# Query latents in fp32r with split weights, later loading of two w_gate slabs, and squares summed by DVE, in an 8-core hybrid encoder kernel

## The chip, the cores and the metric

The kernel runs on the 8 NeuronCores of one Trainium2 chip. Every core executes the same program on its own data; there is no communication between them. The metric is the device time in microseconds of the slowest core. The engines are called PE (TensorE matmul), PEld (its weight load), DVE (VectorE), ACT (ScalarE), POOL (GpSimd) and SP (SyncE, which issues nearly all DMAs).

## The reference

One pre-norm layer with two branches, then a final norm (batch 1, 1024 tokens, width 1024):

```
h = rmsnorm(x, norm_in_g);  z = h @ w_in            # split: q_lat 256, kv_lat 128, k_rope 32, g_mla 512, x_rnn 512, g_rnn 512
q = rmsnorm(q_lat) @ w_q_b -> 8 heads (64 + 32 rotary);  k, v from rmsnorm(kv_lat) @ w_kv_b, k_rope shared by the heads
y_mla = softmax(q k^T / sqrt(96), chunk-causal) v
xr = causal conv of width 4 over x_rnn;  r, i = sigmoid gates of xr (8 blocks of 64)
a = exp(-8 r softplus(-lru));  h_t = a_t h_(t-1) + sqrt(1 - a_t^2) * i_t * xr_t
y = [rmsnorm(y_mla) * silu(g_mla), rmsnorm(h) * silu(g_rnn)];  out = rmsnorm(x + y @ w_out, final_g)
```

All data is float32.

## The kernel before

Each core owns 128 tokens and gets their whole past, shifted so that its own tokens are the last 128 of 1024. Channels lie on partitions. `h_h` and `h_l` are the high and low parts of `x * norm gain`, stored as fp32r: products that matter are made of three fp32r passes (high by high, high by low, low by high). What is multiplied as plain float32 is recorded as two PE instructions for each matmul of the program.

The program is written by hand, engine by engine, with semaphores: each engine executes its own list in order, so the lists are the order of the work. The stages around the change are these.

- x part of the projection (`x_early`, `x_late`, L360): four channel tiles c of x_rnn. Tiles 0 and 1 are summed slab by slab (k = 0..7) as the input arrives, tiles 2 and 3 after that. ACT makes `h_h` (`input_hi`) and the squares of x, DVE makes `h_l` (`input_lo`) and adds the squares (`add_squares`).
- the norm's scale: PE's `sum_squares` (L412) reduces the squares over partitions with eight 128x1 float32 matmuls against ones / 1024; DVE's `root_argument` (L972) adds epsilon; POOL raises it to -1/2 (L1258); PE's `spread_rstd` (L420) transposes it into a row over all partitions, ACT copies that to `rstd_bc` (L843), and DVE's `normalise_x(c)` (L978) scales tile c by it.
- softplus of the decay parameter: DVE's `softplus_start` and `softplus_end`. The latter is 18 instructions of 128x4 or 128x8 elements (L939 to L951), nearly all of which wait for the one before through the semaphore `dve_own`.
- convolution: ACT's `first_tap(c)` (L725), then three dependent DVE instructions in `convolve(c)` (L985 twice, L986), whose two tensor inputs `xpad` and `xr` lie both in SBUF. PE's `rnn_gates(c)` (L447) waits for `conv_done`. On PE `rnn_gates(0)` stands after the first two slabs of tile 3, and all of PE's later work is queued behind it.
- own query latents: PE's `query_latents` (L456) multiplies `h_own` (the sum of `h_h` and `h_l` of the own tokens, made by DVE at L1096) by `w_ql` in float32, eight matmuls of 256 columns. ACT squares the result (`square_queries`, L751), POOL makes the scale `r_q` (`latent_scale`), DVE applies it (L1107), PE transposes (`transpose_query_latents`, L483), ACT copies to `qlT` (`copy_query_latents`, L763), and PE's `queries` (L493) uses it.
- the other latents: `kv_latents(t)` (L477) for eight token tiles, with `wl` already split in high and low side by side: ACT copies the high part (L734), POOL subtracts it for the low part (L1260). DVE's `sum_latents(t)` (L993) adds the two halves out of PSUM.
- own gates (`own_gates`, L512): float32, `w_gate` of eight slabs.

On POOL, the list in this stretch is: split of the last columns of `w_x` (L1255, eight times, with the power L1258 after the fourth), low part of `wl` (L1260), two tiny instructions on the norm's scale (L1262, L1263), then `latent_scale` for the query. On ACT it is: copy of `rstd_bc`, `first_tap(0)`, `(1)`, `(2)`, `gate_tanhs(0)`, `decays(0)`, `first_tap(3)`, `square_queries`, `gate_tanhs(1)` (L741, L745), `decays(1)`, `square_latents(0)`, `(1)`, `copy_query_latents`. SP issues the loads in the order in which they are written and waits in between for `x_ready` (before `w_q`), `g_half_done` and `g_ready` (before the two halves of `w_out`).

The order on PE after the x part begins:

```
rnn_gates(0)
x_late(3, range(LEAD, KD))
query_latents()
rnn_gates(1)
kv_latents(0)
kv_latents(1)
transpose_query_latents()
kv_latents(2)
kv_latents(3)
rnn_gates(2)
queries()
```

## Time and profile before

| what | us |
|---|---|
| median of 3 runs | 164.67 |
| lowest and highest of them | 163.57 and 165.39 |
| the profiled execution, its own time | 163.1 |
| its span on the slowest core (core 7) | 161.3 |
| shortest span of the other cores | 158.1 |

The profiled execution's time is 1.8 us more than the longest span. The span runs from the first to the last instruction of a core. A busy time is the sum over an engine's instructions; where an instruction waits for something inside the engine after it was started, the wait is part of its duration. The granted clock is the share of TensorE's full clock that was passed to it. Cores 6 and 7 had a lower mean granted clock (0.964) than the others (0.989 to 0.997). Rows are of core 7 where nothing else is said.

### The profile page before, as it was taken

Reading aid. Unit: us, or ns where it says so; the run is one execution under the profiler, and the core shown is the slowest. Engines: PE = TensorE matmul, PEld = TensorE weight load, DVE = VectorE, ACT = ScalarE, POOL = GpSimd, SP = SyncE. Lnnn points to the kernel's source line nnn. Section 1 sums busy time; section 2 is a strip of 40 time slices with the busy share of each in tenths; the row PEclk is TensorE's granted clock in tenths of the full one; section 3 lists DMA queues with packets and bytes.
Section 4 is the critical chain, followed back from the end, with each engine's and each line's share of the span. In section 5 each row is a group of like instructions: output and inputs, shape, how many; then the busy total and the mean of one; then the engine's idle time right before and its main releaser. Section 6 shows DMA issues by size and latency. Waiting matters only on the chain.

```text
span 161.3 us, 2360 instructions; the slowest of 8 cores (158.1 to 161.3 us)
## 1 busy us (share of the span) xinstructions
PE 154.2 (96%) x852; PEld 124.2 (77%) x852; DVE 108.7 (67%) x173; ACT 103.9 (64%) x162; POOL 76.2 (47%) x98
## 2 busy tenths in 40 slices
PE   7999999999999999999999999999999999999950
PEld 7888888888884885995799355666889989998850
DVE  0339999812998786662327369989998685645671
ACT  3579898302501954983895999985699957953141
POOL 0377624349900002603680899050508998691210
PEclk9998888899989999899999999999999999999998
DMA  4799999899940007300000000960875300000003
GB/s 127 197 332 323 308 330 293 211 192 302 379 190 4 0 0 215 112 4 0 0 2 4 0 0 19 254 247 13 208 303 129 131 0 4 2 0 0 6 0 130
DMA packets 10236, 20.05 MB, mean 124 GB/s; under 512 B 1776, under 2 KB 5872, under 8 KB 10224
## 3 DMA queue, kind: packets, MB, share of 16 engines
q1 hardware_dynamic: 10080, 19.87, 39.9%
q8 instruction: 7, 0.11, 0.3%
q10 hardware_dynamic: 144, 0.03, 0.2%
q14 instruction: 5, 0.04, 0.1%
HBM read 19.37 MB, written 0.52 MB: 123 GB/s over the span
## 4 chain that ended last, share of the span: by engine, by line
PE 90%; DMA 4%; issue 2%; ACT 1%; SPq 0%; DVE 0%; POOLq 0%; POOL 0%; ACTq 0%
PE ps L360 29%; PE ps L477 11%; PE ps L561 9%; PE ps L512 9%; PE ps L588 7%; PE ps L640 5%; PE ps L447 5%; PE ps L573 4%; DMA x_raw<-xT 4%; PE ps L456 2%; PE ps L493 2%; PE ps L412 1%; PE ps L607 1%; PE ps L525 1%; PE ps L620 1%
## 5 line engine op out<-in xcount | busy, mean ns | idle before, releaser
L360 PE MATMUL ps<-h_h,wx_h 128*128 128x512 f32 x64 | 20.1, 415 | 0.3 <-ACT h_h L706 0.3
L360 PE MATMUL ps<-h_h,wx_l 128*128 128x512 f32 x64 | 19.8, 411 | 0.0
L360 PE MATMUL ps<-h_l,wx_h 128*128 128x512 f32 x64 | 19.1, 410 | 0.0
L477 PE MATMUL ps<-wl,h_h 128*128 128x320 f32 x64 | 18.3, 360 | 0.0
L1039 DVE TENSOR_TENSOR ptl<-ps,pth 128x256 fp32r<-128x256 f32 x32 | 12.0, 418 | 7.1 <-ACT pth L799 7.1
L360 PEld LDWEIGHTS ps<-h_h,wx_h 128*128 128x128 f32 x64 | 12.6, 202 | 3.9 <-issue 0.8
L360 PEld LDWEIGHTS ps<-h_h,wx_l 128*128 128x128 f32 x64 | 12.9, 202 | 2.7
L360 PEld LDWEIGHTS ps<-h_l,wx_h 128*128 128x128 f32 x64 | 12.8, 201 | 2.6
L512 PE MATMUL ps<-w_gate,h_own 128*128 128x512 f32 x32 | 14.5, 595 | 0.0
L477 PE MATMUL ps<-wl,h_l 128*128 128x160 f32 x64 | 14.3, 244 | 0.0
L959 DVE SCALAR_TENSOR_TENSOR h_l<-x_raw,par,h_h 128x1024 fp32r<-128x1024 f32 (+1 forms) x9 | 11.6, 1292 | 2.6 <-ACT squares L708 2.6
L477 PEld LDWEIGHTS ps<-wl,h_h 128*128 128x128 f32 x64 | 12.2, 194 | 1.3 <-issue 1.2
L725 ACT ACTIVATE xr<-xpad,par 128x1024 f32<-128x1024 f32 x4 | 4.9, 1241 | 12.5 <-DVE xpad L978 12.5
L799 ACT ACTIVATE pth<-ps 128x512 fp32r<-128x512 f32 x16 | 9.6, 600 | 5.1 <-PE ps L573 5.1
L1247 POOL TENSOR_TENSOR wo_l<-w_out,wo_h 128x1024 fp32r<-128x1024 f32 x4 | 9.5, 2391 | 7.0 <-ACT wo_h L817 7.0
L706 ACT ACTIVATE h_h<-x_raw,par 128x1024 fp32r<-128x1024 f32 (+1 forms) x10 | 9.8, 977 | 4.6 <-DMA x_raw<-xT 4.5
L477 PEld LDWEIGHTS ps<-wl,h_l 128*128 128x128 f32 x64 | 12.2, 196 | 0.2 <-issue 0.2
L985 DVE SCALAR_TENSOR_TENSOR xr<-xpad,par,xr 128x1024 f32<-128x1024 f32 x8 | 10.3, 1283 | 2.8 <-ACT xr L725 2.6
L1033 DVE TENSOR_REDUCE nmax<-ps 128x1 f32<-128x1024 f32 x8 | 9.8, 1219 | 1.9 <-PE ps L561 1.9
L512 PEld LDWEIGHTS ps<-w_gate,h_own 128*128 128x128 f32 x32 | 5.8, 190 | 6.6 <-issue 6.6
L1298 POOL TENSOR_TENSOR wo_l<-w_out,wo_h 128x1024 fp32r<-128x1024 f32 x4 | 9.5, 2410 | 1.9 <-ACT wo_h L823 1.8
L792 ACT ACTIVATE probs<-ps,nmax 128x1024 f32<-128x1024 f32 x8 | 8.9, 1116 | 1.8 <-DVE nmax L1033 1.7
(200 smaller groups left out, 392.5 us busy)
## 6 DMA issues: line engine op xcount, KB each, us to landing
w_gate<-w_gate SPq DMA_DIRECT2D x2, 2048.0 KB, 14.2
w_out<-w_out SPq DMA_DIRECT2D x2, 2048.0 KB, 10.1
x_raw<-xT SPq DMA_DIRECT2D x6, 512.0 KB, 9.5
x_raw<-xT SPq DMA_DIRECT2D x4, 256.0 KB, 6.0
w_ql<-w_ql SPq DMA_DIRECT2D x1, 1024.0 KB, 14.1
wx_raw<-w_x SPq DMA_DIRECT2D x7, 128.0 KB, 9.1
wq<-w_q SPq DMA_DIRECT2D x1, 768.0 KB, 5.9
wl_raw<-w_lat SPq DMA_DIRECT2D x1, 640.0 KB, 16.2
```

The lines of the kernel that those rows point to most:

```text
L360: mm = pe.matmul(ps[:, b + half, :], l[:, k, P * c:P * c + P], r[:, k, HALF * half:HALF * half + HALF], start=(first and n == 0), stop=last)
L477: mm = pe.matmul(ps[:, kv_bank(t), 0:n], l, r, start=(k == 0 and i == 0), stop=(k == KD - 1 and i == 1))
L512: mm = pe.matmul(ps[:, 4 + half, :], h_own[:, k, :], w_gate[:, k, HALF * half:HALF * half + HALF], start=(k == 0), stop=(k == KD - 1))
L561: mm = pe.matmul(ps[:, b + half, :], l, r[:, HALF * half:HALF * half + HALF], start=(i == 0), stop=(i == 3))
L588: mm = pe.matmul(ps[:, 4, 0:2 * P], l[:, j, :], r[:, c], start=(j == 0 and m == 0), stop=(j == NT - 1 and m == 2))
L706: act.activation(h_h[:, k, c], x_raw[:, k, c], ACT.Copy, scale=column("g_in", k)).then_inc(h_hi, 1)
L799: act.activation(pth[v % 3][:, :], ps[:, 2 + v % 2, :], ACT.Copy).then_inc(pt_hi, 1)
L959: dve.scalar_tensor_tensor(h_l[:, k, c], x_raw[:, k, c], column("g_in", k), f32(h_h[:, k, c]), ALU.mult, ALU.subtract).then_inc(h_lo, 1)
L985: after(dve.scalar_tensor_tensor(y, xpad[c][:, k:k + SEQ], column("conv_w", k * NC + c), y, ALU.mult, ALU.add))
L1033: dve.tensor_reduce(nmax[:, n:n + 1], pair(score_bank(n)), AX.X, ALU.max, negate=True).then_inc(max_ready, 1)
L1039: dve.tensor_tensor(ptl[v % 3][:, c], ps[:, 2 + v % 2, c], f32(pth[v % 3][:, c]), ALU.subtract).then_inc(pt_lo, 1)
L1247: pool.tensor_tensor(wo_l[:, c, :], w_out[:, c, :], f32(wo_h[NC + c][:, :]), ALU.subtract).then_inc(wo_lo, 1)
```

## The change

- `query_latents` takes `h_h` and `h_l` instead of `h_own`, and `w_ql` as two fp32r halves side by side. For each slab it makes one matmul of 512 columns (high by high and low weights) and one of 256 columns (low by high weights). ACT makes the high weights (`query_weights_hi`, after `first_tap(0)`), POOL the low weights (after the two tiny instructions on the scale). The two halves of the result are added by a new DVE instruction after `convolve(3)`; `square_queries` and the scaling read that sum.
- `w_ql` now takes 16 KB a partition, which covers the places of two slabs of `w_gate`. Slabs 0 to 5 of `w_gate` are loaded early into places 2 to 7, and slabs 6 and 7 into places 0 and 1 once `query_latents` is done (`q_ready`). `own_gates` goes by places.
- `sum_squares` transposes the eight 128x128 blocks of squares (float32) into two PSUM banks; `root_argument` reduces them with one DVE instruction over 1024 elements, then multiplies by 1/1024 and adds epsilon. `root_argument` now stands before `softplus_end` on DVE.
- `spread_rstd` stands one slab of tile 2 later on PE. `transpose_query_latents` stands after `kv_latents(2)`.
- PE waits for `h_own` in `own_gates`, no longer in `query_latents`.

```diff
-        load(w_ql[:, :, :], a["w_ql"].rearrange("k p n -> p k n"), ql_in)
+        load(wql_raw[:, :, QR:], a["w_ql"].rearrange("k p n -> p k n"), ql_in)
...
-        for i in range(2):
-            load(w_gate[:, 4 * i:4 * i + 4, :], a["w_gate"][4 * i:4 * i + 4].rearrange("k p n -> p k n"), gate_in[i])
+        for i, ks in enumerate((slice(0, 2), slice(2, KD - 2))):
+            load(w_gate[:, ks.start + 2:ks.stop + 2, :], a["w_gate"][ks].rearrange("k p n -> p k n"), gate_in[i])
...
+        sync.wait_ge(q_ready, 1)
+        load(w_gate[:, 0:2, :], a["w_gate"][KD - 2:KD].rearrange("k p n -> p k n"), gate_in[2])
...
             pe.wait_ge(xsq_added, KD - 1)
+            pe.wait_ge(const_in, 16)
             for t in range(NT):
-                mm = pe.matmul(ps[:, 6, t:t + 1], squares[:, P * t:P * t + P], ones[:, 0:1], start=True, stop=True)
+                mm = pe.transpose(ps[:, 6 + t // 4, P * (t % 4):P * (t % 4) + P], squares[:, P * t:P * t + P], ident)
...
-            pe.wait_ge(ql_in, 16)
-            pe.wait_ge(hown_ready, 1)
+            pe.wait_ge(wql_lo, 1)
             pe.wait_ge(normed, 3)
             for k in range(KD):
-                mm = pe.matmul(ps[:, 4, 0:QR], h_own[:, k, :], w_ql[:, k, :], start=(k == 0), stop=(k == KD - 1))
+                wide, narrow = (h_h[:, k, OWN], w_ql[:, k, :], 2 * QR), (h_l[:, k, OWN], w_ql[:, k, 0:QR], QR)
+                for i, (l, r, n) in enumerate((wide, narrow) if k < KD - 1 else (narrow, wide)):
+                    mm = pe.matmul(ps[:, 4, 0:n], l, r, start=(k == 0 and i == 0), stop=(k == KD - 1 and i == 1))
...
+        def query_weights_hi():
+            act.wait_ge(ql_in, 16)
+            act.activation(w_ql[:, :, 0:QR], wql_raw[:, :, QR:], ACT.Copy).then_inc(wql_hi, 1)
...
         def square_queries():
-            act.wait_ge(q_ready, 1)
-            act.activation(unused_sq[:, :], ps[:, 4, 0:QR], ACT.Square, accum_out=ssq_q[:, :]).then_inc(qsq_done, 1)
+            act.wait_ge(q_summed, 1)
+            act.activation(unused_sq[:, :], ql[:, :], ACT.Square, accum_out=ssq_q[:, :]).then_inc(qsq_done, 1)
...
-            dve.tensor_scalar(rstd_x[:, :], ps[:, 6, 0:NT], EPS, None, ALU.add).then_inc(ssq_copied, 1)
+            after(dve.tensor_reduce(rstd_x[:, :], pair(6).rearrange("p (t n) -> p t n", n=P), AX.X, ALU.add))
+            dve.tensor_scalar(rstd_x[:, :], rstd_x[:, :], 1.0 / D, EPS, ALU.mult, ALU.add).then_inc(ssq_copied, 1)
...
+        root_argument()
         softplus_end()
-        root_argument()
...
         convolve(3)
+        dve.wait_ge(q_ready, 1)
+        dve.tensor_reduce(ql[:, :], ps[:, 4, :].rearrange("p (two e) -> p e two", two=2), AX.X, ALU.add).then_inc(q_summed, 1)
         sum_latents(0)
         dve.wait_ge(rq_ready, 1)
-        dve.tensor_scalar(ql[:, :], ps[:, 4, 0:QR], r_q[:, :], None, ALU.mult).then_inc(ql_ready, 1)
+        dve.tensor_scalar(ql[:, :], ql[:, :], r_q[:, :], None, ALU.mult).then_inc(ql_ready, 1)
...
+        pool.wait_ge(wql_hi, 1)
+        pool.tensor_tensor(w_ql[:, :, QR:], wql_raw[:, :, QR:], f32(w_ql[:, :, 0:QR]), ALU.subtract).then_inc(wql_lo, 1)
         pool.wait_ge(rstdx_ready, 3)
         pool.wait_ge(qsq_done, 1)
```

The order of instructions on DVE between the input and the first normalisation, before (`sp` is softplus' small tile; L972 is `root_argument`, L978 `normalise_x(0)`; a number at a tile's name is a buffer's):

```order
L941 TENSOR_TENSOR sp<-sp 128x4 [waits dve_own]
L942 TENSOR_TENSOR sp<-sp 128x4 [waits dve_own]
L943 TENSOR_SCALAR sp<-sp 128x4 [waits dve_own]
L945 SCALAR_TENSOR_TENSOR sp<-sp 128x4 [waits dve_own] x7
L946 SCALAR_TENSOR_TENSOR sp<-sp 128x4 [waits dve_own]
L947 TENSOR_SCALAR sp<-sp 128x4 [waits dve_own]
L948 SCALAR_TENSOR_TENSOR sp<-sp 128x4 [waits dve_own]
L949 TENSOR_SCALAR sp_62<-sp 128x4 [waits dve_own]
L950 TENSOR_SCALAR half_bias<-par 128x8
L951 TENSOR_SCALAR sp_63<-sp 128x4
L972 TENSOR_SCALAR rstd_x<-ps 128x8 [waits ssq_ready]
L978 TENSOR_TENSOR xpad_132<-ps,rstd_bc 128x1024 [waits bc_copied,x_ready]
```

The same place on DVE in the changed kernel:

```order
L986 TENSOR_REDUCE rstd_x<-ps 128x8 [waits ssq_ready]
L987 TENSOR_SCALAR rstd_x<-rstd_x 128x8 [waits dve_own]
L953 TENSOR_SCALAR sp<-sp 128x4 [waits sp_exp]
L954 RECIPROCAL sp<-sp 128x4 [waits dve_own]
L955 TENSOR_TENSOR sp<-sp 128x4 [waits dve_own]
L956 TENSOR_TENSOR sp<-sp 128x4 [waits dve_own]
L957 TENSOR_SCALAR sp<-sp 128x4 [waits dve_own]
L959 SCALAR_TENSOR_TENSOR sp<-sp 128x4 [waits dve_own] x7
L960 SCALAR_TENSOR_TENSOR sp<-sp 128x4 [waits dve_own]
L961 TENSOR_SCALAR sp<-sp 128x4 [waits dve_own]
L962 SCALAR_TENSOR_TENSOR sp<-sp 128x4 [waits dve_own]
```

The reduction and the scaling now stand ahead of all of softplus, whose last three instructions and then `normalise_x(0)` follow.

POOL's list from the power of the norm's scale on, before (`wx_l` and `wl` are low parts of weights, L1207 is the first instruction of the query's scale):

```order
L1258 TENSOR_TENSOR rstd_x<-rstd_x,minus_half 128x8 [waits ssq_copied]
L1255 TENSOR_TENSOR wx_l<-wx_raw,wx_h 128x256 [waits wx_rest_hi] x4
L1260 TENSOR_TENSOR wl<-wl_raw,wl 128x8x160 [waits wl_hi]
L1262 TENSOR_SCALAR half_rstd<-rstd_x 128x1 [waits rstdx_ready]
L1263 TENSOR_TENSOR rstd_x_sq<-rstd_x 128x8
L1207 TENSOR_TENSOR rstd_60<-rstd_x_sq,ssq_q 128x1 [waits qsq_done,rstdx_ready]
```

And in the changed kernel:

```order
L1275 TENSOR_TENSOR rstd_x<-rstd_x,minus_half 128x8 [waits ssq_copied]
L1272 TENSOR_TENSOR wx_l<-wx_raw,wx_h 128x256 [waits wx_rest_hi] x4
L1277 TENSOR_TENSOR wl<-wl_raw,wl 128x8x160 [waits wl_hi]
L1279 TENSOR_SCALAR half_rstd<-rstd_x 128x1 [waits rstdx_ready]
L1280 TENSOR_TENSOR rstd_x_sq<-rstd_x 128x8
L1282 TENSOR_TENSOR w_ql<-wql_raw,w_ql 128x8x256 [waits wql_hi]
L1224 TENSOR_TENSOR rstd_60<-rstd_x_sq,ssq_q 128x1 [waits qsq_done,rstdx_ready]
```

One instruction of 8 by 256 elements a partition, with two SBUF inputs, is new.

ACT's list around it, before (`xr` are the first taps, `ra` the gates' tanh):

```order
L843 ACTIVATE rstd_bc<-ps 128x512 [waits bc_ready] x2
L725 ACTIVATE xr_148<-xpad_132,par 128x1024 [waits normed]
L725 ACTIVATE xr_149<-xpad_133,par 128x1024 [waits normed]
L725 ACTIVATE xr_150<-xpad_134,par 128x1024 [waits normed]
L741 ACTIVATE ra_98<-ps,half_bias 128x1024 [waits gate_ready,sp_ready]
```

And in the changed kernel:

```order
L856 ACTIVATE rstd_bc<-ps 128x512 [waits bc_ready] x2
L734 ACTIVATE xr_149<-xpad_133,par 128x1024 [waits normed]
L743 ACTIVATE w_ql<-wql_raw 128x8x256 [waits ql_in]
L734 ACTIVATE xr_150<-xpad_134,par 128x1024 [waits normed]
L734 ACTIVATE xr_151<-xpad_135,par 128x1024 [waits normed]
L754 ACTIVATE ra_98<-ps,half_bias 128x1024 [waits gate_ready,sp_ready]
```

The copy of the query weights stands between the first two taps, so POOL's new instruction can start only behind `normalise_x(0)` and `first_tap(0)`.

## Rows read from the trace of the kernel before

**Rows 1.** The page's busy shares, and the view of cores.

```profile
PE 154.2 (96%) x852; PEld 124.2 (77%) x852; DVE 108.7 (67%) x173; ACT 103.9 (64%) x162; POOL 76.2 (47%) x98
...
core 7: 161.3 us, clock 0.964
```

**Rows 2.** The chain that ended last, pieces: start us, us, what.

```profile
32.72 1.68 PE ps L412 x16
...
37.72 0.87 PE ps L420 x8
...
48.69 2.06 PE ps L447 x16
50.75 8.40 PE ps L360 x36
59.15 3.46 PE ps L456 x16
...
75.65 2.78 PE ps L493 x8
```

**Rows 3.** Waits of PE on core 0: us, times, longest.

```profile
PE ps L483 <- DVE ql L1107: 0.7, 1, 0.7
```

**Rows 4.** DVE in order of time: start us, us, instruction, [idle before].

```profile
29.13 0.69 DVE L939 TENSOR_SCALAR sp<-sp 128x4 f32<-128x4 f32 x1
...
30.68 1.34 DVE L945 SCALAR_TENSOR_TENSOR sp<-sp 128x4 f32<-128x4 f32 x7
...
39.39 2.36 DVE L978 TENSOR_TENSOR xpad<-ps,rstd_bc 128x1024 f32<-128x1024 f32 x2 [4.78 <-ACT rstd_bc L843]
41.66 1.49 DVE L1096 TENSOR_TENSOR h_own<-h_h,h_l 128x1024 f32<-128x1024 f32 x1
43.07 2.59 DVE L985 SCALAR_TENSOR_TENSOR xr<-xpad,par,xr 128x1024 f32<-128x1024 f32 x2
...
65.00 1.28 DVE L986 SCALAR_TENSOR_TENSOR xr<-xpad,par,xr 128x1024 f32<-128x1024 f32 x1
```

**Rows 5.** POOL in order of time.

```profile
27.40 2.40 POOL L1255 TENSOR_TENSOR wx_l<-wx_raw,wx_h 128x256 fp32r<-128x256 f32 x2
34.68 1.67 POOL L1258 TENSOR_TENSOR rstd_x<-rstd_x,minus_half 128x8 f32<-128x8 f32 x1 [4.88 <-DVE rstd_x L972]
36.32 2.82 POOL L1255 TENSOR_TENSOR wx_l<-wx_raw,wx_h 128x256 fp32r<-128x256 f32 x4
39.09 2.97 POOL L1260 TENSOR_TENSOR wl<-wl_raw,wl 128x1280 fp32r<-128x1280 f32 x1
42.02 1.18 POOL L1262 TENSOR_SCALAR half_rstd<-rstd_x 128x1 f32<-128x1 f32 x1
```

**Rows 6.** POOL and DVE where both work on SBUF, in order of time.

```profile
97.83 3.36 POOL L1242 TENSOR_TENSOR xr<-mh,xr 128x1024 f32<-128x1024 f32 x1
...
100.01 3.33 DVE L1017 TENSOR_TENSOR_SCAN mh<-ra,xr 128x1024 f32<-128x1024 f32 x1
...
108.25 4.46 DVE L1017 TENSOR_TENSOR_SCAN mh<-ra,xr 128x1024 f32<-128x1024 f32 x2
```

**Rows 7.** The page's groups: a DVE reduction of 1024 elements from PSUM.

```profile
L1033 DVE TENSOR_REDUCE nmax<-ps 128x1 f32<-128x1024 f32 x8 | 9.8, 1219 | 1.9 <-PE ps L561 1.9
```

**Rows 8.** ACT in order of time.

```profile
30.77 1.27 ACT L734 ACTIVATE wl<-wl_raw 128x1280 fp32r<-128x1280 f32 x1 [2.25 <-DMA wl_raw<-w_lat]
...
62.64 0.38 ACT L751 ACTIVATE unused_sq<-ps 128x256 f32<-128x256 f32 x1 [0.31 <-PE ps L456]
...
64.77 1.12 ACT L741 ACTIVATE ra<-ps,half_bias 128x1024 f32<-128x1024 f32 x1 [1.66 <-PE ps L447]
...
71.04 0.61 ACT L763 ACTIVATE qlT<-ps,par 128x128 f32<-128x128 f32 x2
```

**Rows 9.** Core 0 after PE's last work: length, five engines, PEclk, DMA, GB/s.

```profile
157.00:159.00 2.00, 0.00 (x0) 0.00 (x0) 0.00 (x0) 0.00 (x0) 0.00 (x0) 0.50 0.48 193
```

**Rows 10.** DMA issues of the page: KB each, median us to landing.

```profile
w_gate<-w_gate SPq DMA_DIRECT2D x2, 2048.0 KB, 14.2
```

More of the change, by code:

```diff
@@ L190, in build @@
     E = region(40)
-    w_ql, w_gate = packed(E, E + 40 * KB, ("w_ql", [P, KD, QR], F32), ("w_gate", [P, KD, 2 * RNN], F32))
+    w_ql, = packed(E, E + 16 * KB, ("w_ql", [P, KD, 2 * QR], F32R))
+    wql_raw = at("wql_raw", [P, KD, 2 * QR], E)
+    w_gate = at("w_gate", [P, KD, 2 * RNN], E + 8 * KB)
     zkv, ql, qlT = packed(E, E + 8 * KB, ("zkv", [P, NT, LAT], F32), ("ql", [P, QR], F32), ("qlT", [P, 2, P], F32))
@@ L241, in build @@
     wx_rest_in = [sem(f"wx_rest_in{i}") for i in range(3)]
-    gate_in = [sem(f"gate_in{i}") for i in range(2)]
+    gate_in = [sem(f"gate_in{i}") for i in range(3)]
     wout_in = [sem(f"wout_in{i}") for i in range(2)]
@@ L254, in build @@
         "x_ready", "tapped", "conv_done", "gate_ready", "tanh_done", "ix_done"))
+    wql_hi, wql_lo, q_summed = sem("wql_hi"), sem("wql_lo"), sem("q_summed")
     inverted, half_scanned, mean_ready = sem("inverted"), sem("half_scanned"), sem("mean_ready")
@@ L506, in own_gates @@
             if first == 0:
+                pe.wait_ge(hown_ready, 1)
                 pe.wait_ge(qlT_ready, 1)
                 pe.wait_ge(kv_summed, NT)
-            for k in range(first, last):
-                pe.wait_ge(gate_in[k // 4], 16)
+            for place in range(first, last):
+                k = (place - 2) % KD
+                pe.wait_ge(gate_in[(2, 0, 1, 1)[place // 2]], 16)
                 for half in range(2):
-                    mm = pe.matmul(ps[:, 4 + half, :], h_own[:, k, :], w_gate[:, k, HALF * half:HALF * half + HALF],
-                                   start=(k == 0), stop=(k == KD - 1))
-                if k == KD // 2 - 1:
+                    mm = pe.matmul(ps[:, 4 + half, :], h_own[:, k, :], w_gate[:, place, HALF * half:HALF * half + HALF],
+                                   start=(place == 0), stop=(place == KD - 1))
+                if place == KD // 2 - 1:
                     mm.then_inc(g_half_done, 1)
@@ L646, in _ @@
         x_early()
-        x_late(2, range(AHEAD, AHEAD + 1))
+        x_late(2, range(AHEAD, AHEAD + 2))
         spread_rstd()
-        x_late(2, range(AHEAD + 1, KD))
+        x_late(2, range(AHEAD + 2, KD))
         x_late(3, range(LEAD))
@@ L656, in _ @@
         kv_latents(1)
+        kv_latents(2)
         transpose_query_latents()
-        kv_latents(2)
         kv_latents(3)
@@ L844, in _ @@
         first_tap(0)
+        query_weights_hi()
         first_tap(1)
```

## The prediction

> **What bounds the kernel now.** I read the clock and span of each core first: core 7 ends last, at 161.3 us [rows 1]. Its profiled execution took 163.1 us, 1.8 more than the span. Then the page's busy shares and the chain that ended last: PE is busy for 96% of the span, and the chain is one PE piece after another [rows 1, 2]. So a microsecond of PE work saved is a microsecond gained, if PE is not made to wait, and a wait of PE is lost in full. Next come the lists in order of time of DVE, POOL and ACT between 26 and 77 us, for everything that PE's `rnn_gates(0)` waits for. The point to see there: DVE starts `convolve(0)` at 43.07 and needs three instructions of 1.28, so it is done at 46.95, and PE arrives at 48.69 [rows 2, 4]. The cover is 1.7 us. Last, the places where POOL and DVE work on SBUF at the same time, because the change puts work of both there.
>
> What they show: POOL's and DVE's instructions exclude each other when both read SBUF and DVE's has two SBUF tensors or is a scaling from SBUF to SBUF. POOL's L1242 ends at 101.19; the scan that DVE started at 100.01 took 3.33, while its two fellows took 4.46 together. Taken off from 103.34, one scan of 2.2 leaves 101.1: it began when POOL ended [rows 6]. It holds for tiny instructions as well: L939, 128x4 elements, started at 29.13 and took 0.69, up to 29.82, and POOL's L1255 ended at 29.80; the seven L945 of the same size had a pitch of 0.19 [rows 4, 5]. And they take turns: POOL's L1260 ended at 42.06, then `h_own` ran (41.66 to 43.15), and POOL's one-element L1262, started at 42.02, needed 1.18 because it came behind `h_own`; the first step of `convolve(0)` followed at 43.07 [rows 4, 5]. Whoever waits gets the next turn, and a turn lasts a whole instruction. Reductions and products out of PSUM are not held.
>
> **The change part by part**, for core 7 in the profiled execution.
>
> *PE work.* The squares took 1.68 (32.72 to 34.40). Eight transposes of 128x128 cost 0.87, as those of `spread_rstd` do [rows 2], so they end at 33.6: 0.81 saved. The query latents took 3.46. Now there are eight pairs of 512 and 256 fp32r columns. The remaining x_late work has 36 matmuls of 512 columns in 8.40 [rows 2], 0.233 each. The lower bound for a pair is 1.5 of these by columns, 0.35; the upper is two of them, 0.47. The eight give 2.8 to 3.7; I take 2.85, the end to which the columns point, which saves 0.6. On core 0 PE also waited 0.7 for the scaled query latents [rows 3], and the later transpose is put against that; core 7 has no such wait, so I count nothing for it. If that were all, the change would bring about 1.4 us.
>
> *DVE's and POOL's new order.* Before, softplus ran from 29.13, mostly while POOL had nothing to do, and `normalise_x(0)` at 39.39 waited for ACT alone [rows 4]. Now the reduction comes first and waits for PE. It starts at 33.6 and takes 1.22 (rows of that size from PSUM [rows 7]), the scaling another 0.2: 35.05. Then POOL starts its power (1.67 [rows 5]), to 36.8, and goes on without a pause with four L1255 (2.82) and L1260 (2.97), while DVE has 18 tiny instructions, each of which can only ask when the one before has finished. During the power two pass (one is in front of it, the reciprocal has a single input); the third waits. From then on one passes per POOL instruction: the third after the power, four more after the four L1255, the eighth after L1260, at 36.8 + 2.8 + 2.95 + 0.2 = 42.75, two beside the two short ones, at 43.0. Eight are left, at 0.19 and the last three closer: 44.4. `normalise_x(0)` starts at 44.4 instead of 39.39, 5.0 later. ACT's copy of the scale is no longer what it waits for: `spread_rstd` moves from 37.72 by -0.81 and by the one slab before it (six matmuls, 1.4), to 38.3, and is hidden.
>
> No row shows a DVE instruction held by a power. If it is not held, seven more pass during the power, and the end is 43.2, so this cost is 3.8 to 5.0; every other long POOL instruction in these rows holds, and I take 5.0. By the Trainium skill's page "SBUF — State Buffer", section "SBUF: two separate sides", the pair of ports that DVE and GpSimd share is given to one instruction for its whole length; by that the power holds too, and the sum would be by the upper end.
>
> *The split of the query weights.* `normalise_x(0)` and `(1)` take 2.27 (39.39 to 41.66), `h_own` 1.1 when POOL doesn't hold it, so `convolve(0)` starts at 47.8 and its first step ends at 49.1. On ACT, `first_tap(0)` begins behind the first normalisation, at 45.6, and is put at the 1.27 of the copy of 1280 elements; the copy of 2048 takes 1.27 x 2048 / 1280 = 2.03 [rows 8]: 48.9. So POOL's new instruction asks while DVE is in that first step. It lasts 2.97 x 2048 / 1280 = 4.75 [rows 5] and gets the next turn, 49.1 to 53.85; the second step of `convolve(0)` waits for that long, and the third ends at 56.4. Were the copy over 2.5 us later, it would hit `convolve(1)` instead: a cost at the same place in DVE's list, so the sum below would stay.
>
> *PE's wait.* PE reaches `rnn_gates(0)` at 48.69 - 0.8 = 47.9, and `convolve(0)` is done at 56.4. It waits 8.5 us. The savings above lie within that wait.
>
> *What follows.* `convolve(0)` is 56.4 - 46.95 = 9.45 late. All of DVE's next work (`convolve(1)`, `normalise_x(2)`, `convolve(2)`, the first gates with ACT, `normalise_x(3)`, `convolve(3)`) is a chain of DVE and ACT that moves by the same 9.45: `convolve(3)` ended at 66.28 [rows 4], now at 75.7. PE needs from 56.4 the gates (2.06) and 8.40 of tile 3 [rows 2], to 66.9, before `normalise_x(3)` asks for it at about 69.3. The new addition of the query halves (512 columns, half of the 1.22) ends at 76.3; ACT, which is held back at `square_queries` until then, squares to 76.95 (0.38 [rows 8], and 0.2 estimated for reading the sum out) and only now begins `gate_tanhs(1)`. From there to the end of the copy to `qlT` was 64.77 to 71.65, 6.88 [rows 8]: 83.85, and the fourth latents' sum, behind the same exponentials on DVE, 84.2. PE's `queries` needs both and started at 75.65 [rows 2]: 8.55 later than before. Its own work from the query latents to there took 16.5 (59.15 to 75.65 [rows 2]), now 0.6 less: from 66.9 it gets there at 82.8. So it waits 1.4 more, at the query's transpose or here, and in this slack a lower clock after the long pause is lost: without work the granted clock of core 0 fell to 0.50, 1.2 of 2.4 GHz [rows 9].
>
> The later loading of two w_gate slabs costs nothing: they are asked for at about 70, land within 14.2 even at the old size [rows 10], and `own_gates` comes after four more latent tiles behind `queries`. After `queries` ACT and DVE move with PE, and I count no change.
>
> *The sum.* 161.3 + 8.55 = 169.85 of span, 171.65 of time against 163.1 for the same execution. The median of the runs shown is 164.67, 1.57 over it. Where that excess lies in PE's pace between 34 and 84 us, it is now hidden behind DVE; I take half of it, and predict 172.4.
>
> **Rivals.**
>
> *One of the two blocks is missing.* If softplus gets through at its old pace, `normalise_x(0)` starts at 40 and POOL's split falls on the last step of `convolve(0)`, done at 52.4; PE waits 4.5, and the chain behind is 4 us shorter than forecast: 167.6 to 168.4. If instead the split costs DVE nothing, the sum is 171.65 - 4.75 = 166.9 to 168. For it: I placed each turn to within some tenths from one execution. Against it: both kinds of holding stand in rows, for large and for tiny instructions.
>
> *No holding, the PE work decides.* It is one mechanism: DVE gets softplus and `convolve(0)` done by the time PE arrives, 47.9. Its place is DVE's list between 35 and 48 us, and it decides from the point where POOL's work in there (L1255, L1260, the split) no longer takes turns with DVE. Then 1.4 are gained: 161.7 against the profiled 163.1, and 163.3 against the median, 0.9% faster. Against it speak the rows on L939 and the scan.
>
> *The split lands later and holds twice, or the restart costs more.* If the low clock outlasts the slack by 2 us, or the waits push ACT's later tanh and copies behind PE by as much, it is 174 to 177. Nothing in the rows asks for more than that.
>
> **How the numbers follow.** The forecast has 0.72, with 170.0 to 175.5 as its own range (the power not holding takes 1.25 off; the full excess and the restart add up to 3). One block missing has 0.13, no holding 0.11, the dearer case 0.04. The range from 166.8 to 175.8 takes in the first two and leaves out the third and most of the last. About 1% is what a measurement of this kernel can tell from no change. No holding gives 0.9% at the centre, so its 0.11 falls to both sides: faster 0.06, within 1% 0.05; all else is slower, 0.89.
>
> **What would show it.** Right: in the changed profile PE waits some 8 us at `rnn_gates(0)`, for DVE; softplus' instructions stretch from 35 to about 44, several with durations of a POOL instruction; the second step of `convolve(0)` takes about 6 us beside POOL's split of 4.75; PE waits again at the query's transpose and at `queries`. Wrong: softplus done by 39 us, or `convolve(0)` with three steps of 1.28, or no wait of PE there. The savings should show whatever the sum is: 0.87 for eight transposes, about 2.85 for the query latents.

## The result, and the profile after

The changed kernel took 171.10 us, median of 5 runs (170.74 to 171.48), against 164.67 us of the kernel before, measured beside it (163.57 to 165.39). The ratio is 1.045, with a 95% interval of 1.0345 to 1.0555: slower. All ratios here are to the kernel before on the same chip, and they leave out executions in which the cores of one die ran slower than the others, which occur with several versions, the kernel before among them, so that 1.045 is not 171.10 / 164.67 = 1.039 and some versions below have few times. On another chip, where the kernel before took 161.2, the changed kernel took 167.92 us, 1.0405 (1.0372 to 1.0438). On the first chip cores 6 and 7 end last with either kernel; the second has no such pair, so its ratio is the cleaner one.

The execution that the profile shows took 171.47 us, with a span of 169.7 on core 6. The view of cores, and the page's busy shares and shares of the chain that ended last:

```profile
core 0: 166.0 us, clock 0.962
...
core 6: 169.7 us, clock 0.937
```

```profile
PE 154.2 (91%) x844; PEld 122.9 (72%) x844; DVE 118.8 (70%) x175; ACT 105.4 (62%) x163; POOL 76.7 (45%) x99
...
PE 78%; DVE 12%; DMA 3%; issue 2%; ACT 1%; SPq 0%; POOLq 0%; POOL 0%; ACTq 0%
```

PE is busy for the same 154.2 us as before, but in a longer span: 91% instead of 96% [rows 1]. The chain is no longer PE alone. PE's longest wait (us in total, times, longest):

```profile
PE ps L453 <- DVE xr L1001: 7.2, 1, 7.2
```

L453 is `rnn_gates`, L1001 the last step of `convolve`. The pieces of the chain on core 6 (start us, us, what), whose fellows of before are in [rows 2]:

```profile
32.33 0.92 PE ps L418 x8
...
36.59 0.60 DVE sp L959
...
39.30 2.88 DVE sp L962
...
45.96 1.21 DVE xr L1000
...
47.19 5.42 DVE xr L1000
...
54.06 3.69 PE ps L453 x16
57.75 8.86 PE ps L365 x36
66.62 3.11 PE ps L463 x16
...
83.07 2.78 PE ps L500 x8
```

Between the squares (L418) and `rnn_gates(0)` at 54.06 the chain runs through DVE. `queries` (L500) start at 83.07, where core 7 before had 75.65 [rows 2]. DVE and POOL of core 6 in that stretch, in order of time (compare [rows 4, 5]):

```profile
33.27 1.22 DVE L986 TENSOR_REDUCE rstd_x<-ps 128x8 f32<-128x1024 f32 x1 [4.43 <-PE ps L418]
...
35.61 2.26 DVE L959 SCALAR_TENSOR_TENSOR sp<-sp 128x4 f32<-128x4 f32 x7
37.91 0.65 DVE L960 SCALAR_TENSOR_TENSOR sp<-sp 128x4 f32<-128x4 f32 x1
38.59 0.67 DVE L961 TENSOR_SCALAR sp<-sp 128x4 f32<-128x4 f32 x1
39.30 2.87 DVE L962 SCALAR_TENSOR_TENSOR sp<-sp 128x4 f32<-128x4 f32 x1
...
42.48 2.34 DVE L993 TENSOR_TENSOR xpad<-ps,rstd_bc 128x1024 f32<-128x1024 f32 x2
44.75 1.21 DVE L1111 TENSOR_TENSOR h_own<-h_h,h_l 128x1024 f32<-128x1024 f32 x1
45.88 6.71 DVE L1000 SCALAR_TENSOR_TENSOR xr<-xpad,par,xr 128x1024 f32<-128x1024 f32 x2
```

```profile
34.78 1.67 POOL L1275 TENSOR_TENSOR rstd_x<-rstd_x,minus_half 128x8 f32<-128x8 f32 x1 [5.35 <-DVE rstd_x L987]
36.41 2.83 POOL L1272 TENSOR_TENSOR wx_l<-wx_raw,wx_h 128x256 fp32r<-128x256 f32 x4
39.20 2.96 POOL L1277 TENSOR_TENSOR wl<-wl_raw,wl 128x1280 fp32r<-128x1280 f32 x1
...
46.87 4.65 POOL L1282 TENSOR_TENSOR w_ql<-wql_raw,w_ql 128x2048 fp32r<-128x2048 f32 x1 [4.39 <-ACT w_ql L743]
```

Put the two lists side by side. The prediction says that POOL and DVE take turns: when both want SBUF, one instruction of the one runs, then one of the other. A softplus step of 128x4 elements takes 0.17; L960 and L961 took 0.65 and 0.67, as long as one L1272, and L962 took 2.87, until L1277 ended at 42.16. The second step of `convolve(0)` began at 47.19 and ended at 52.61, 1.09 behind POOL's split (51.52), about a step's own length. So each of these DVE steps paid one whole instruction of POOL. But L959 began at 35.61 while POOL's power L1275 ran until 36.45, and the first five of its seven steps went through at 0.2 each (in the chain the first long one is the sixth, at 36.59): the power did not hold them.

What follows PE's wait is its clock. The view of windows, core 6 (length; PE, PEld, DVE, ACT, POOL busy; granted clock; DMA):

```profile
44.00:47.00 3.00, 2.87 (x13) 2.06 (x11) 3.00 (x3) 3.00 (x3) 0.14 (x1) 1.00 0.00 0
...
54.00:58.00 4.00, 3.94 (x17) 1.20 (x18) 3.93 (x4) 0.00 (x0) 0.00 (x0) 0.50 0.01 4
58.00:62.00 4.00, 4.00 (x17) 3.25 (x17) 2.65 (x3) 3.06 (x3) 0.00 (x0) 0.91 0.00 0
```

After the pause the first four microseconds of work were granted a clock of 0.50, 1.2 of 2.4 GHz: `rnn_gates(0)` took 3.69 instead of 2.06, and the 36 matmuls behind it 8.86 instead of 8.40 [rows 2].

Cores start at different times and end their first stage at different times, so I compare versions in three stretches, read from PE's list in order of time on each core: from the end of the squares (the last instruction of `sum_squares`) to the start of `rnn_gates(0)`, from there to the first matmul of `queries`, and from there to the end of the span. Lowest and highest of the eight cores, in us:

| kernel | ratio | squares to rnn_gates(0) | to queries | to the end |
|---|---|---|---|---|
| before | 1 | 13.7–14.2 | 26.9–27.1 | 85.7–86.0 |
| after | 1.045 | 20.8 | 27.5–29.1 | 85.7–86.7 |
| after, second chip | 1.0405 | 20.8–20.9 | 27.5–28.3 | 85.7–86.0 |
| e4 order alone (on before) | 1.009 | 15.5–15.6 | 27.0–27.1 | 85.7–86.0 |
| e8 squares alone (on before) | 1.015 | 15.4–18.7 | 26.1–27.1 | 85.7–86.0 |
| e9 query part alone | 1.031 | 18.2–18.6 | 27.5–28.2 | 85.7–85.9 |
| e1 after, softplus first | 1.041 | 20.1–20.7 | 27.5–28.2 | 85.7–86.0 |
| e2 after, split in eight | 1.028 | 17.4 | 28.7 | 85.7–86.0 |
| e3b after, split left out | 1.030 | 16.7 | 29.3–30.2 | 85.7–86.0 |
| e6c both | 1.011 | 15.9–16.5 | 27.5–27.6 | 85.7–86.1 |
| e7c | 1.007 | 16.2–17.0 | 25.5 (27.1 on core 7) | 85.8–86.0 |
| e7d | – | 14.9–15.8 | 25.5 | 85.8–86.1 |
| e7f | 0.983 | 13.5–14.0 | 25.5 | 85.8–86.0 |

The squares themselves, 0.8 us shorter with the transposes, lie ahead of the first stretch. Most of the loss lies in the first stretch: 6.8 us. Only cores 6 and 7 of the first chip lost 0.9 in the last one; core 6 was granted 0.92 to 0.98 there, in stretches of 10 us between 100 and 130, while PE had no pause. What lowered it is not known; the second chip does not show it.

### The profile page after: what moved, and what is told of

Its sections match the earlier page's. It is cut to its first block, busy times and chain, and to the rows that moved or that the text cites. A ratio compares the mean times of both kernels' runs of the same rounds, so it can differ in the third digit from the quotient of the medians.

```text
span 169.7 us, 2351 instructions; the slowest of 8 cores (164.8 to 169.7 us)
## 1 busy us (share of the span) xinstructions
PE 154.2 (91%) x844; PEld 122.9 (72%) x844; DVE 118.8 (70%) x175; ACT 105.4 (62%) x163; POOL 76.7 (45%) x99
## 4 chain that ended last, share of the span: by engine, by line
PE 78%; DVE 12%; DMA 3%; issue 2%; ACT 1%; SPq 0%; POOLq 0%; POOL 0%; ACTq 0%
PE ps L365 20%; PE ps L484 10%; PE ps L570 9%; PE ps L521 9%; PE ps L597 7%; PE ps L453 6%; PE ps L649 5%; PE ps L582 4%; DVE xr L1000 4%; DMA x_raw<-xT 3%; PE ps L463 2%; DVE sp L962 2%; PE ps L500 2%; DVE xpad L993 1%; DVE sp L959 1%
## 5 line engine op out<-in xcount | busy, mean ns | idle before, releaser
L453 PE MATMUL ps<-xr,gw 64*64 64x512 f32 x64 | 9.9, 745 | 7.2 <-DVE xr L1001 7.2
L1000 DVE SCALAR_TENSOR_TENSOR xr<-xpad,par,xr 128x1024 f32<-128x1024 f32 x8 | 14.4, 1797 | 2.8 <-ACT xr L734 2.6
L521 PE MATMUL ps<-w_gate,h_own 128*128 128x512 f32 x32 | 15.1, 615 | 0.0
L1264 POOL TENSOR_TENSOR wo_l<-w_out,wo_h 128x1024 fp32r<-128x1024 f32 x4 | 9.5, 2399 | 7.6 <-ACT wo_h L830 7.6
## 6 DMA issues: line engine op xcount, KB each, us to landing
wql_raw<-w_ql SPq DMA_DIRECT2D x1, 1024.0 KB, 14.9
```

The lines of the kernel that those rows point to most:

```text
L453: mm = pe.matmul(ps[col:col + 64, 2 * g + half, :], gw[rows, c, col:col + 64], xr[c][rows, HALF * half:HALF * half + HALF], start=True, st ...
L521: mm = pe.matmul(ps[:, 4 + half, :], h_own[:, k, :], w_gate[:, place, HALF * half:HALF * half + HALF], start=(place == 0), stop=(place == ...
L1000: after(dve.scalar_tensor_tensor(y, xpad[c][:, k:k + SEQ], column("conv_w", k * NC + c), y, ALU.mult, ALU.add))
```

## The experiments

**Again, on a second chip.** The changed kernel, unaltered.

> The changed kernel itself, once more, beside the other three of this group. Theory (the cause lies in each core's own order of work): rnn_gates(0) starts 20.8 us after the end of the squares' transposes on every core, PE waits 7.2 us ahead of it, and the time is 1.035 to 1.055 of that of the kernel before. Rival (the loss hangs on two late cores of the first measurement, 6 and 7, whose granted clock was lower): the ratio is 1.02 to 1.03.

1.0405; the wait is 7.2 us and the first stretch 20.8 to 20.9 on every core. The loss is no matter of two late cores.

**e4: the new order alone**, on the kernel before.

```diff
-        softplus_end()
         root_argument()
+        softplus_end()
         normalise_x(0)
```

> The kernel before, with one edit of the change alone: root_argument ahead of softplus_end. Theory (turns): softplus's longer steps fall on GpSimd's root steps, normalise_x(0) starts near 42.4 instead of 39.4, convolve(0) ends near 49.6, PE waits 1 to 2 us at rnn_gates(0) where it waited up to 0.7, and the time is 165.3 to 166.5 us. Rival (GpSimd's power does not hold VectorE and the order costs nothing on the path, since root_argument comes earlier by as much): no change, 164.2 to 165.1 us.

162.32 us, 1.0087 (1.0071 to 1.0104): as the theory had it. PE's waits on core 0:

```profile
PE ps L447 <- DVE xr L986: 1.7, 1, 1.7
```

On this core `normalise_x(0)` comes 8.0 us after the squares' end (39.49 - 31.48), where core 7 before had 5.0. The stretch to `rnn_gates(0)` is 1.5 us longer, and the kernel by 1.4. Even with no reduction of the squares and no split, the softplus behind the root argument meets POOL's L1255 and L1260 and is paid for.

**e1: the old order, in the changed kernel.** The same two lines the other way round.

> The changed kernel with one edit undone: softplus_end stands ahead of root_argument again, as in the kernel before. Theory (turns): what delayed normalise_x(0) to 42.5 us is that the softplus now runs while GpSimd works the root's steps, and VectorE and GpSimd take turns on whole instructions; with the softplus done ahead, normalise_x(0) starts near 39.4, GpSimd's split of w_ql (4.65 us) still falls on convolve(0), which ends near 51 instead of 53.9, PE's wait at rnn_gates(0) on core 6 is near 4.2 instead of 7.2, and the time is 167 to 168.5 us. Rival 1 (what VectorE was given besides, the reduction of the squares, is the cost and the order is not): normalise_x(0) stays at 42 or later and the time within 0.5 of 171.1. Rival 2 (the order is all of it): the wait at rnn_gates(0) is gone and the time 163.5 to 164.5.

Two times, 168.01 and 167.10, 1.041 (1.0372 to 1.0448), beside 1.0405 and 1.045 for the changed kernel: the theory's gain of 2.6 to 4.1 us is not there. The time is the first rival's, but its reason does not hold. On core 6, DVE and POOL:

```profile
38.03 2.36 DVE L993 TENSOR_TENSOR xpad<-ps,rstd_bc 128x1024 f32<-128x1024 f32 x2 [3.74 <-ACT rstd_bc L856]
40.30 2.50 DVE L1111 TENSOR_TENSOR h_own<-h_h,h_l 128x1024 f32<-128x1024 f32 x1
42.73 6.90 DVE L1000 SCALAR_TENSOR_TENSOR xr<-xpad,par,xr 128x1024 f32<-128x1024 f32 x2
```

```profile
38.76 2.96 POOL L1277 TENSOR_TENSOR wl<-wl_raw,wl 128x1280 fp32r<-128x1280 f32 x1
...
44.02 4.52 POOL L1282 TENSOR_TENSOR w_ql<-wql_raw,w_ql 128x2048 fp32r<-128x2048 f32 x1
```

`normalise_x(0)` comes 7.2 us after the squares' end (38.03 - 30.83) instead of 9.25 (42.48 - 33.23), so that part of the expectation held. But POOL's L1277, which had held the softplus, now holds `h_own` (2.50 instead of 1.21), and the split falls on `convolve(0)` as before. Of the 2.05 gained 0.6 are left at `rnn_gates(0)`. PE's wait there is 5.7, 1.5 less, but PE now also waits at `spread_rstd`: 0.8 on this core, 0.6 to 1.2 on the eight, for the reduction that stands behind the softplus again. My theory was too simple: reordering DVE alone did not remove a turn here, it handed it to the next instruction that needs one.

**e2: the split in eight instructions.**

```diff
-        pool.tensor_tensor(w_ql[:, :, QR:], wql_raw[:, :, QR:], f32(w_ql[:, :, 0:QR]), ALU.subtract).then_inc(wql_lo, 1)
+        for k in range(KD):
+            ins = pool.tensor_tensor(w_ql[:, k, QR:], wql_raw[:, k, QR:], f32(w_ql[:, k, 0:QR]), ALU.subtract)
+        ins.then_inc(wql_lo, 1)
```

> The changed kernel, with GpSimd's one subtraction of 2048 columns a partition written as eight of 256 columns. Theory (turns): VectorE waits for one instruction of GpSimd at a time, so convolve(0)'s steps wait about 0.6 us each instead of 4.2 once; convolve(0) ends near 51 instead of 53.9, PE's wait on core 6 is near 4.2 instead of 7.2, the time 167.5 to 168.5 us. Rival (what counts is GpSimd's sum of work on the data, not the length of an instruction): convolve(0) ends near 53.9 and the time stays within 0.5 of 171.1.

165.15 us, 1.0278 (1.0239 to 1.0318); PE's wait is 3.8. Core 0:

```profile
44.03 2.94 DVE L1000 SCALAR_TENSOR_TENSOR xr<-xpad,par,xr 128x1024 f32<-128x1024 f32 x2
...
48.55 3.41 DVE L1000 SCALAR_TENSOR_TENSOR xr<-xpad,par,xr 128x1024 f32<-128x1024 f32 x2
```

```profile
45.00 10.61 POOL L1283 TENSOR_TENSOR w_ql<-wql_raw,w_ql 128x256 fp32r<-128x256 f32 x8 [4.39 <-ACT w_ql L743]
```

The same work of POOL, stretched to 10.61 us, now takes a little from every step of DVE, in `convolve(0)` (2.94 for its first two) and in `convolve(1)` (3.41): beside the busy DVE a piece of POOL takes 1.70 and a step of DVE 1.63, each waiting for the other. So the length of one instruction sets what a waiting DVE pays, and the rival, POOL's sum of work, fell: PE's wait is 3.8 with the same work. The gain (some 2 us beside the second chip's 1.0405) is smaller than expected: with `convolve(1)` and what follows late as well, the second stretch became 28.7 us.

**e3b: no split by POOL.** It leaves out the subtraction of the high weights.

```diff
+        act.wait_ge(wql_hi, 1)
+        act.activation(w_ql[:, :, QR:], wql_raw[:, :, QR:], ACT.Copy).then_inc(wql_lo, 1)
         gate_tanhs(0)
...
-        pool.tensor_tensor(w_ql[:, :, QR:], wql_raw[:, :, QR:], f32(w_ql[:, :, 0:QR]), ALU.subtract).then_inc(wql_lo, 1)
```

> The changed kernel without GpSimd's split. It leaves out the subtraction of the high weights: ScalarE copies the raw query weights into the low half after first_tap(2) instead (one more instruction of some 1.9 us there). Theory (turns): convolve(0)'s steps take 1.2 to 1.3 us each, it ends near 50, PE's wait on core 6 is 2.8 to 3.2 instead of 7.2, and the time is 166.5 to 167.5 us. Rival (convolve(0) was late because of the normalisation alone, and the long step only filled a wait for something else, its taps from ScalarE for one): convolve(0) ends near 53.9 and the time stays near 171.

165.43 us, 1.0296 (1.0247 to 1.0346). PE's waits on core 3:

```profile
PE ps L453 <- DVE xr L1003: 3.1, 1, 3.1
PE ps L490 <- DVE ql L1126: 2.1, 1, 2.1
```

The wait at `rnn_gates(0)` is 3.1, in the theory's 2.8 to 3.2: the split alone is 4.1 us of the 7.2. By its ratio that is 169.5 us on the first chip's scale, 2 us above the expected range: my substitute, a copy of 1.90 on ACT just ahead of `gate_tanhs(0)`, was itself in the way of the queries: on core 3 `rnn_gates(0)` ended at 49.74, the copy ran from 53.81 to 55.70, and `gate_tanhs(0)` could begin only at 55.61. PE has a new wait at L490, the query's transpose. A stand-in needs a place as carefully chosen as the thing it stands for.

**e9: the query part alone**, without the new squares, softplus first.

```diff
-                mm = pe.transpose(ps[:, 6 + t // 4, P * (t % 4):P * (t % 4) + P], squares[:, P * t:P * t + P], ident)
+                mm = pe.matmul(ps[:, 6, t:t + 1], squares[:, P * t:P * t + P], ones[:, 0:1], start=True, stop=True)
...
-            after(dve.tensor_reduce(rstd_x[:, :], pair(6).rearrange("p (t n) -> p t n", n=P), AX.X, ALU.add))
-            dve.tensor_scalar(rstd_x[:, :], rstd_x[:, :], 1.0 / D, EPS, ALU.mult, ALU.add).then_inc(ssq_copied, 1)
+            dve.tensor_scalar(rstd_x[:, :], ps[:, 6, 0:NT], EPS, None, ALU.add).then_inc(ssq_copied, 1)
```

> The changed kernel with the squares put back as they were (16 matmuls with one column, no reduction on VectorE) and softplus_end ahead of root_argument: the query latents' part and w_gate's later slabs alone. Theory (GpSimd's split by itself holds convolve(0) for one whole instruction): rnn_gates(0) starts 18 to 18.6 us after the squares' end instead of 14.0, PE waits 4 to 4.8 us there, and the time is 1.026 to 1.034 of the kernel before. Rival (the split costs only together with the other order): 1.0 to 1.012.

166.05 us, 1.0307 (1.0275 to 1.034): as the theory had it, in the stretch (18.2 to 18.6) and the wait (4.4 to 4.9; core 0 is shown).

```profile
PE ps L452 <- DVE xr L999: 4.7, 1, 4.7
```

The split costs its turn with the old order as well.

**e8: the squares alone**, on the kernel before, softplus first (e9's lines the other way round).

> The kernel before with the first part of the change alone: the squares transposed by TensorE and summed by VectorE, softplus_end still ahead of root_argument. Theory (the squares are ready 0.85 us sooner, but VectorE is then still at softplus, so that the reduction's 1.05 us more lies on the path and TensorE's 0.85 us does not): normalise_x(0) comes about 1 us later than in the kernel before, PE waits 0.8 to 1.8 us at rnn_gates(0), where the kernel before has no wait, and the time is 1.002 to 1.008 of the kernel before. Rival (the saved 0.85 us of TensorE is a gain): 0.993 to 0.997.

163.44 us, 1.0153 (1.0113 to 1.0193): worse than either theory had it. There is no wait at `rnn_gates(0)`; PE waits earlier, on core 2:

```profile
PE ps L421 <- POOL rstd_x L1260: 3.4, 1, 3.4
```

```profile
34.99 1.22 DVE L973 TENSOR_REDUCE rstd_x<-ps 128x8 f32<-128x1024 f32 x1
```

The squares were ready at 31.76, but the reduction stood behind eighteen softplus steps and began at 34.99, so PE, which takes its instructions in order, stood 3.4 us (1.6 to 3.4 on the eight cores) at L421, `spread_rstd`, with the work of `x_late` behind it. On cores 2, 6 and 7 the granted clock then fell to between 0.50 and 0.60 in stretches of 2 us (core 2: 0.50 from 40 to 42), and their first stretch is 17.6 to 18.7, against 15.4 to 16.3 on the five cores whose clock held. So the slowest core's time contains the wait and the low clock behind it. I had put the loss at the wrong place. This is what the change's other edits are about: the reduction ahead of the softplus, and one more slab ahead of `spread_rstd`. With them PE has no wait at `spread_rstd`, but the softplus meets POOL's turns (e4).

**e6c: softplus first and no split.** It leaves out the subtraction of the high weights, as e3b does, with ACT's copy between `first_tap(1)` and `first_tap(2)`.

> The changed kernel with softplus_end ahead of root_argument and without GpSimd's split. It leaves out the subtraction of the high weights: ScalarE copies the raw query weights into the low half between first_tap(1) and first_tap(2), where it has nothing to do. Theory (the two turn-takings together are the loss, and each alone shields the other): rnn_gates(0) starts 15.5 to 16.5 us after the squares' end instead of 20.8, PE waits 0.8 to 1.8 us, at the 2.4 GHz level afterwards, and the time is 1.005 to 1.012 of the kernel before. Rival (something besides, as the wider query matmuls or the reduction of the squares, costs 2 us or more): 1.02 and above.

162.68 us, 1.011 (1.0074 to 1.0146): the theory's numbers. PE's waits on core 0:

```profile
PE ps L453 <- DVE xr L1003: 1.4, 1, 1.4
PE ps L426 <- POOL rstd_x L1277: 0.8, 1, 0.8
```

With both turn-takings gone, 3 of the 4% are gone. What is left are this wait of 1.4, e8's wait at `spread_rstd` (L426), and 1.1 and 0.6 at the query's transpose and at `queries`.

**e5: PE kept busy in the pause.**

```diff
+            if c == 0:
+                for _ in range(28):
+                    pe.matmul(ps[:, 3, :], h_h[:, 0, 0:P], h_h[:, 1, 0:HALF], start=True, stop=True)
             pe.wait_ge(conv_done, c + 1)
```

> The changed kernel with 28 matmuls of 128x512 on data at hand put ahead of PE's wait at rnn_gates(0), whose result nobody reads; they fill some 6 of the 7.2 us. Theory (the granted clock after the pause is part of the loss): rnn_gates(0) takes 1.95 us as in the kernel before instead of 3.69, from its start to the queries 27.0 to 27.3 us pass instead of 27.5 to 28.9, and the time is 0.5 to 1.5 us below the changed kernel's. Rival (as the prediction had it: the clock's loss is hidden in the wait that comes later): the time is that of the changed kernel within 0.3 us.

167.52 us, 1.0398 (1.0366 to 1.043), beside 167.92 and 1.0405 for the changed kernel on the same chip: 0.4 us less, between the two forecasts (up to 0.3, and 0.5 to 1.5) and within the noise. The clock did stay up, with `rnn_gates(0)` on core 0 from 51.74 to 53.69 in 1.95, but from its start to the queries 27.6 us pass on every core, as much as in the changed kernel (27.5 to 28.3). Windows of core 0, then PE's waits on core 7:

```profile
51.00:54.00 3.00, 2.26 (x18) 0.85 (x19) 2.96 (x3) 0.00 (x0) 0.00 (x0) 1.00 0.00 0
```

```profile
PE ps L493 <- DVE ql L1127: 1.2, 1, 1.2
PE ps L456 <- DVE xr L1004: 0.9, 1, 0.9
PE ps L503 <- DVE zkv L1011: 0.6, 1, 0.6
```

With the clock held, PE waits 1.2 at the query's transpose and 0.6 at `queries`, for the chain of DVE and ACT. My theory here (0.5 to 1.5 us to be gained) fell, and the prediction's statement, which was the rival, stands on this chip: nearly all that the low clock costs is hidden in those waits.

**e7c, e7d, e7f: keeping the saving.** e7c puts softplus first, has DVE subtract the high weights in four steps while it waits for `rstd_bc`, makes `h_own` after `gate_input(1)` and sums the query halves right after `normalise_x(3)`.

```diff
-        root_argument()
         softplus_end()
+        root_argument()
+        dve.wait_ge(wql_hi, 1)
+        for k in range(0, KD, 2):
+            ins = dve.tensor_tensor(w_ql[:, k:k + 2, QR:], wql_raw[:, k:k + 2, QR:], f32(w_ql[:, k:k + 2, 0:QR]), ALU.subtract)
+        ins.then_inc(wql_lo, 1)
```

> A version meant to keep what the change saves: softplus_end ahead of root_argument; ScalarE rounds the query weights right after the latent weights; VectorE, not GpSimd, subtracts them in four steps of 512 columns in the 3.7 us in which it waits for rstd_bc; h_own is made after gate_input(1), and the query latents' two halves are summed after normalise_x(3). Theory: no long step of GpSimd meets convolve(0), so PE waits under 1 us at rnn_gates(0), the squares' 0.8 us stays saved, and the time is 0.99 to 1.0 of the kernel before. Rival (the steps of 512 columns delay GpSimd's power and its steps behind it, by turns): normalise_x(0) comes 1 us or more later than without them, and the time is 1.01 or above.

162.35 us, 1.0066 (1.0042 to 1.0089). The long wait is gone, but the weights come late; on ACT, and PE's waits, core 7:

```profile
34.44 1.91 ACT L743 ACTIVATE w_ql<-wql_raw 128x2048 fp32r<-128x2048 f32 x1 [3.40 <-DMA wql_raw<-w_ql]
```

```profile
PE ps L453 <- DVE xr L1001: 2.0, 1, 2.0
PE ps L426 <- POOL rstd_x L1279: 1.2, 1, 1.2
```

The four steps then met POOL's L1276 by turns and took 4.47 together, which is the rival's mechanism; the ratio lies between the theory's 1.0 and the rival's 1.01. After its wait of 2.0 this core was granted a clock of 0.50 between 50 and 52 us, and took 27.1 to the queries where the others took 25.5.

e7d loads `w_ql` ahead of `w_lat` and rounds it first.

> The version before this one in the row (e7c_best) with w_ql loaded ahead of w_lat and rounded by ScalarE ahead of it. Theory (there VectorE's four steps began only at 36.4 us, since w_ql had landed at 34.4, and met GpSimd's steps by turns): they now begin at 34.3 to 34.6 us, beside GpSimd's power, which doesn't take turns, and are done by 37; normalise_x(0) starts at about 38.2 us instead of 38.5 to 40.8, PE waits under 0.8 us at rnn_gates(0), and the time is 0.98 to 0.99 of the kernel before. Rival (the four steps hold back the power, or the latent weights that now come later are missed elsewhere): 1.0 or above.

One time, 160.31 beside 160.77, and so no ratio. Core 7's DVE and POOL:

```profile
35.25 2.49 DVE L1110 TENSOR_TENSOR w_ql<-wql_raw,w_ql 128x512 fp32r<-128x512 f32 x4
```

```profile
35.42 2.04 POOL L1279 TENSOR_TENSOR rstd_x<-rstd_x,minus_half 128x8 f32<-128x8 f32 x1 [4.57 <-DVE rstd_x L987]
```

Four steps of 512 columns ran through beside the power, at 0.62 each, and the power took 2.04 instead of 1.67. PE's wait at `rnn_gates(0)` is 0.3 to 0.4, under the 0.8 expected; 0.7 to 1.6 are left at `spread_rstd`, e8's wait.

e7f divides the softplus: five steps ahead of the reduction, where DVE waits for the squares anyway, twelve after `normalise_x(2)`, where it waits for ACT.

```diff
-        softplus_end()
+        softplus_end(0)
         root_argument()
...
         normalise_x(2)
+        softplus_end(1)
         convolve(2)
```

> The version e7d_best with the softplus divided: its first five steps and half_bias ahead of root_argument, in the 1.3 us in which VectorE waits for the squares anyway, the other twelve after normalise_x(2), where VectorE waits 1.3 us for ScalarE. Theory (what was left of the loss there is the reduction behind the whole softplus, for which PE waits 1.0 to 1.6 us at spread_rstd): that wait is under 0.5 us, rnn_gates(0) starts 14.0 to 14.6 us after the squares' end instead of 14.9 to 15.8, from there to the queries 25.5 to 25.9 us pass, and the time is 0.983 to 0.993 of the kernel before. Rival (the late steps of the softplus hold convolve(2) and ScalarE's decays(0), and the queries come late by that): 26.5 us or more from rnn_gates(0) to the queries, and 0.995 or above.

158.34 us, median of 6 (157.76 to 158.79), 0.9826 (0.98 to 0.9852): faster than both kernels, and slightly better than expected. Core 0: DVE, POOL, PE's waits, and the query latents in the chain:

```profile
33.63 3.04 DVE L1112 TENSOR_TENSOR w_ql<-wql_raw,w_ql 128x512 fp32r<-128x512 f32 x4 [0.18 <-ACT w_ql L743]
37.85 2.36 DVE L995 TENSOR_TENSOR xpad<-ps,rstd_bc 128x1024 f32<-128x1024 f32 x2 [1.18 <-ACT rstd_bc L858]
```

```profile
33.53 1.67 POOL L1282 TENSOR_TENSOR rstd_x<-rstd_x,minus_half 128x8 f32<-128x8 f32 x1 [2.45 <-DVE rstd_x L989]
```

```profile
PE ps L453 <- DVE xr L1003: 0.2, 1, 0.2
```

```profile
55.82 2.81 PE ps L463 x16
```

`normalise_x(0)` waits for ACT alone again, as in [rows 4], and the query latents at full clock take 2.81, the prediction's 2.85. PE has no wait at `spread_rstd`. Of the 2.6 us gained, the squares are 0.8 and the stretch to the queries 1.5. The power, which here starts 0.1 ahead of DVE's first step, takes its 1.67.

## Why the prediction was right and where it missed

Slower was right, and by the mechanism that it named: POOL and DVE take turns on whole instructions, and PE waits for that at `rnn_gates(0)`. Several of its terms missed. In its steps:

- *Savings of PE.* The transposes took 0.92 (0.87 forecast) in place of 1.68. The query latents took 3.11 on core 6, where the clock was not at 2.4 GHz throughout, and 2.81 in e7f. The saving is real and does not show, since PE waits longer than it saves.
- *Softplus by turns.* Right for L1272 and L1277. Wrong in "During the power two pass": nine did (L954 to L957, five of L959), the seven more of its lower case. `normalise_x(0)` began at 42.48, not 44.4: 9.25 us after the squares' end, where the prediction had 10.8, and 9.6 for a power that does not hold. No row of before showed the power, and the pull of the other rows, which all hold, gave the wrong end.
- *The split.* 4.65 for 4.75 forecast, on the second step of `convolve(0)`, which took 5.42 for "about 6". e3b and e9 show this term apart: 4.1 and, between the medians of the cores, 4.3 us of the first stretch, the largest of the change.
- *PE's wait.* 7.2 for 8.5. Most of the difference is the power's.
- *Two more waits of PE, 1.4 together, at the transpose and at `queries`.* On core 6 neither occurred; the low clock took their place (of the other cores two waited at `queries`, core 1 for 0.6 and core 4 for 0.2). e5 brings them back (1.2 and 0.6) at the same time of the kernel. The chain behind them was sized rightly: on core 6 it took 6.85 us from the start of `gate_tanhs(1)` to the end of the copy to `qlT` (74.27 to 81.12), for 6.88. On cores 6 and 7 of the first chip the clock took more than the slack: 28.9 and 29.1 us to the queries against 27.5 to 28.2 on the others.
- *No change after `queries`.* True on six cores and on the second chip, the later loading of `w_gate` included: PE waited for none of it in `own_gates`. On cores 6 and 7, which set the first time, 0.9 were lost there.
- *The sum.* The span was forecast at 169.85 and is 169.7. That is closer than its terms, and the closeness is luck: `rnn_gates(0)` began 2.3 us earlier than forecast (54.06 for 56.4), and the two terms just named gave it back on core 6. Cores 0 to 5, without those losses at the end, became 6.4 to 8.0 us longer, and the second chip's time 6.7, where 7.7 was forecast for the median. The half of the median's excess that was added on top (172.4 against 171.65) was not called for; the median was 171.10.

The Trainium skill's page "SBUF — State Buffer", section "SBUF: two separate sides", has the instruction that starts first keep the shared pair of ports throughout. The trace agrees for the subtractions, from 128x256 (a step of 0.17 took 0.65) to 128x2048 (a step of 1.28 took 5.42). For the power of 128x8 it does not, and the measurement decides: nine steps of DVE passed in its 1.67 us, seven of them with two SBUF inputs, and in e7d larger ones.

What the parts cost alone (0.9% the order, 1.5% the squares, 3.1% the query part) adds up to 5.5, more than the 4.1 to 4.5 of the whole. They overlap, since the new order takes away a wait that the squares bring: PE waits at `spread_rstd` in e8 and e1, and not in the changed kernel. How much of the whole belongs to which is not shown further.

## What to carry to other kernels

Before work is given to POOL, write beside each of its instructions which DVE instruction with two SBUF operands (or scaling from SBUF to SBUF, as L961 here) can be waiting when it starts: in these runs that one paid the whole length of every subtraction, and moving DVE's work only chose who paid. Short work that nobody needs yet (here the softplus) is best divided over the engine's own waits, and a split of weights belongs on the engine and at the time where that engine waits anyway. A saving on the bounding engine counts only once everything that it waits for has come forward by as much: e7f needed five moves for its 1.7%.
